# One plain chunk in place of two at the head of each up projection

**Profiler page.** The page is one execution under the profiler, slowest core; times in us unless marked ns, Lnnn a source line. Parts: engine busy times, 40 slices in busy tenths (PEclk is TensorE's granted clock), DMA queues, the critical chain, the costliest instruction groups (busy, mean ns, idle before and its releaser), DMA issues.

```text
span 2215.6 us, 32419 instructions
## 1 busy us (share of the span) xinstructions
PE 2203.4 (99%) x13130; PEld 1910.7 (86%) x13130; DVE 1624.1 (73%) x2428; ACT 1141.1 (52%) x1843; POOL 0.2 (0%) x4
## 2 busy tenths in 40 slices
PE   9999999999999999999999999999999999999999
PEld 7777899999778999998899888998987767898997
DVE  5755978787676969697777796776764777786774
ACT  5755644444475634355534563543555886543542
POOL 0000000000000000000000000000000000000000
PEclk9999999999999999999999999999999999999999
DMA  4222223232322223232311222222232112232222
GB/s 153 79 86 77 95 96 110 90 115 70 108 94 83 96 96 104 97 115 67 130 66 59 79 106 101 96 99 106 78 126 76 58 58 76 96 112 98 96 92 99
DMA packets 37300, 206.94 MB, mean 93 GB/s; under 512 B 4256, under 2 KB 4768, under 8 KB 17824
## 3 DMA queue, kind: packets, MB, share of 16 engines
q1 hardware_dynamic: 34560, 199.17, 25.6%
q10 hardware_dynamic: 2592, 5.70, 0.8%
HBM read 202.76 MB, written 2.10 MB: 92 GB/s over the span
## 4 chain that ended last, share of the span: by engine, by line
PE 93%; DVE 4%; ACT 2%; issue 1%; DMA 0%; ACTq 0%; DVEq 0%
PE ps L985 30%; PE ps L346 18%; PE ps L348 18%; PE ps L347 18%; PE ps L1508 2%; PE ps L2708 1%; PE ps L1563 1%; PE ps L1532 1%; DVE low_w L422 1%; PE ps L2239 1%; PE ps L1558 1%; ACT high_w L401 1%; PE ps L2727 1%; PE ps L1524 1%; PE ps L1214 1%
## 5 line engine op out<-in xcount | busy, mean ns | idle before, releaser
L422 DVE TENSOR_TENSOR low_w<-raw_w,high_w 128x2048 fp32r<-128x2048 f32 (+4 forms) x211 | 420.2, 1993 | 101.5 <-ACT high_w L401 101.3
L401 ACT ACTIVATE high_w<-raw_w 128x2048 fp32r<-128x2048 f32 (+4 forms) x211 | 352.1, 1670 | 147.7 <-DMA raw_w<-in_w_m_dn 93.8
L346 PE MATMUL ps<-ffn_hidh,high_w 128*128 128x512 f32 x864 | 336.6, 390 | 0.1
L347 PE MATMUL ps<-ffn_hidl,high_w 128*128 128x512 f32 x864 | 336.3, 389 | 0.0
L348 PE MATMUL ps<-ffn_hidh,low_w 128*128 128x512 f32 x864 | 336.1, 389 | 0.0
L985 PE MATMUL ps<-forms_th,forms_s 128*128 128x256 f32 x816 | 231.0, 283 | 1.9 <-ACT forms_kept L1031 1.9
L985 PE MATMUL ps<-xh,high_w 128*128 128x256 f32 x816 | 230.9, 283 | 0.0
L985 PE MATMUL ps<-xl,high_w 128*128 128x256 f32 x816 | 230.9, 283 | 0.0
L985 PE MATMUL ps<-xh,low_w 128*128 128x256 f32 x816 | 230.9, 283 | 0.0
L985 PE MATMUL ps<-forms_th,form_lows_s 128*128 128x256 f32 x816 | 230.9, 283 | 0.0
L985 PE MATMUL ps<-form_lows_t,forms_s 128*128 128x256 f32 x816 | 230.9, 283 | 0.0
(11 more groups left out here) (348 smaller groups left out, 4552.2 us busy)
## 6 DMA issues: line engine op xcount, KB each, us to landing
raw_w<-in_w_f_gu SPq DMA_DIRECT2D x44, 1024.0 KB, 4.8
raw_w<-in_w_m_up SPq DMA_DIRECT2D x32, 1024.0 KB, 4.8
raw_w<-in_w_m_dn SPq DMA_DIRECT2D x24, 1024.0 KB, 4.8
raw_w<-in_w_f_dn SPq DMA_DIRECT2D x8, 1024.0 KB, 4.8
raw_w<-in_w_m_dn SPq DMA_DIRECT2D x16, 512.0 KB, 3.4
raw_w<-in_w_b_qk SPq DMA_DIRECT2D x8, 1024.0 KB, 4.8
raw_w<-in_w_f_dn SPq DMA_DIRECT2D x8, 896.0 KB, 4.6
raw_w<-in_w_f_dn SPq DMA_DIRECT2D x16, 448.0 KB, 3.2
```

What stands on the lines that cost most here:

```text
L346: pe.matmul(out, sh, mh, start=start, stop=False)
L347: pe.matmul(out, sh, ml, start=False, stop=False)
L401: act.activation(wh[slot][:, 0:elems], raw[slot][:, 0:elems], ACT.Copy).then_inc(w_rounded, 1)
L422: dve.tensor_tensor(wl[slot][:, 0:elems], raw[slot][:, 0:elems], wh[slot][:, 0:elems].bitcast(F32), ALU.subtract).then_inc(w_split, 1)
```

**Starting point.**

| what | before |
|---|---|
| median of 3 runs | 2218.63 us (2217.88 to 2218.88) |
| profiled execution | 2217.73 us, span 2215.6 us |
| TensorE (PE) busy | 2203.4 us, 99% |
| VectorE (DVE) busy | 1624.1 us, 73% |
| ScalarE (ACT) busy | 1141.1 us, 52% |
| chain that ended last | PE 93%, DVE 4%, ACT 2%, issue 1% |
| TensorE clock granted | 1.00 over the span |

**Reference program.**

```python
def _swiglu(h, w_gate_up, w_down):            # first block, layers 0 and 1
    gu = h @ w_gate_up
    gate, up = gu[..., :D_FF], gu[..., D_FF:]
    return (jax.nn.silu(gate) * up) @ w_down

def sqrelu_mlp(xn, w1, w2):                   # second block, layers 0 and 1
    return jnp.square(jax.nn.relu(xn @ w1)) @ w2

h = h + _swiglu(_rmsnorm(h, ffn_norm[layer]), f_w_gate_up[layer], f_w_down[layer])
h = h + sqrelu_mlp(rms_norm(h, mlp_norm[layer]), mlp_w1[layer], mlp_w2[layer])
```

**Patch.** At the head of each of the four up projections, one chunk instead of two is plain, so four chunks go from the plain form to the formed one. The first formed chunk is now the next but one behind the mixer's last output chunk. Behind that output chunk VectorE makes the sums of this weight chunk where it split the weights of the second plain chunk, and ScalarE rounds those sums where it rounded those weights. In the plain chunk ScalarE rounds the weights of the first formed chunk and then the sums of the one after it.

```diff
@@ -172,7 +172,7 @@
-    PLAIN = 2
+    PLAIN = 1
@@ -862,9 +862,11 @@   (resid_act)
                 fold_act(act, F, n)
             if F and n == end and not F.inner and not forms:
                 sums_high(act, F)
-            round_weights(act, c + 2)
             if forms and n == end:
+                round_sums(act, c + 2)
                 sums_high(act, F)
+            else:
+                round_weights(act, c + 2)
             if n and forms:
                 forms_gain(act, F, n - 1)
                 forms_high(act, F, n - 1)
@@ -908,9 +910,11 @@   (resid_dve)
             fold_dve(dve, F, n)
             if n == end and not F.inner and not forms:
                 sums_low(dve, F)
-            split_weights(dve, c + 2)
             if n == end and forms:
+                sum_weights(dve, c + 2)
                 sums_low(dve, F)
+            else:
+                split_weights(dve, c + 2)
             if n and forms:
                 forms_dve(dve, F, n - 1)
@@ -1072,10 +1076,8 @@   (up_act)
                     square(n - 1)
                     rounded(n - 1)
                     rounded(n - 1, 1)
-                if n < U.plain - 1:
-                    round_weights(act, c + 2)
-                else:
-                    round_sums(act, c + 2)
+                round_weights(act, c + 1)
+                round_sums(act, c + 2)
             elif n and n == U.plain:
                 keep(act, U, c, 0)
                 keep(act, U, c, 1)
```

**Estimate beforehand.** TensorE, 99% busy, was taken to bound the kernel. Per head 7.1 + 2.3 + 0.9 - 0.84 = 9.5 us, over four heads 38 us slower, gave 2256.5 us, between 2241 and 2271, with chance 0.91 of slower.

**Outcome.** Change in run time: +2.0%.

| what | before | after |
|---|---|---|
| median | 2218.53 us (2217.88 to 2218.88, 4 runs) | 2263.11 us (2262.91 to 2263.71, 4 runs) |
| ratio | | 1.0202 (95% interval 1.019 to 1.0214) |
| span of the profiled execution | 2215.6 us | 2261.1 us |

The change made the kernel 44.6 us slower, 2.0%. The forecast was 2256.5 us, between 2241 and 2271.

A forecast was written before the change was run, and what follows sets the result against it.

The forecast's parts named there:

- The saving: At each head, turning a plain chunk (10.89 us) into a seven-product chunk (about 10.05 us) saves 0.84 us, 3.3 us in all.
- The wait for the input sums: Ahead of each head's first seven-product chunk, TensorE idles 7.1 us for the last remainder of the input sums, at about 244.7 us.
- The wait for the weights: At each head's second product, TensorE loses another 2.3 us until the chunk's own weights, rounded behind the norm's root, are split.
- the second seven-product chunk keeps its present short stall: At each head, the stall at the second seven-product chunk was to stay as before; no added time was counted.
- The wait at the fourth product of the first seven-product chunk: About 0.9 us lost per head, as that product's evacuation queues behind the rounding of the next sums.
- The other side: Without the split, sums and weights are ready at 237.62, only the matmul saving remains: 2215.3 us; chances 0.06 faster, 0.03 within 0.2%.

**Why the prediction was right.**

**The main cause.** The second plain chunk (48 matmuls, 10.9 us) was the time in which VectorE and ScalarE finished what the first seven-product chunk reads: the sums of the input and the chunk's own weights, each rounded to a high part with the rest as a low part. Without it TensorE stands idle 7.5 us (238.45 to 245.95 us at the first of four heads) for the last low part of the input sums, and then for the weights. With the last two steps of the input sums left out alone, the kernel took 2240.8 us in place of 2263.1; with the weights rounded ahead of the norm's root as well, 2226.4 us, 0.4% above the kernel before. In the kernel with two plain chunks the omission of the two steps brought nothing clear of noise (2216.5 against 2218.3 us). So some 36 of the 45 us go with these two waits, and one hides part of the other: the omission alone brought 22 us, the earlier weights alone 6, both together 36.

**The saving: right in kind, never seen in the sum.** A seven-product chunk was put 0.84 us below a plain one, from 84 matmuls spaced 0.12 us. At full clock that spacing is in the trace after too, but the saving is less than a tenth of what one head loses.

**The wait for the input sums: predicted 7.1 us, measured 7.5 us.** The forecast had the last low part of the input sums at 244.7 us, where TensorE now wants it at 237.6; it came at 245.0, less the 0.83 us by which this execution ran late. The reason given, ScalarE's rounding of the weight sums ahead of what VectorE waits for, holds: with that rounding put back behind the last gains of the input, the low part came about 2 us earlier and the kernel took 2255.1 us.

**The wait for the weights: predicted 2.3 us.** The forecast had ScalarE round them behind the norm's root, so that they are split 2.3 us after the first product ends. With the clock kept up by matmuls that nothing needs, the wait is 2.1 us; in the changed kernel the profile shows 0.7 us, because the first product itself ran at half clock and used up the rest. Rounding the weights ahead of the root, and nothing else, took this wait away and brought the kernel to 2256.7 us.

**The clock: no term, and it needed almost none.** After the wait the granted clock was 0.50 (1.2 GHz) and matmuls of 256 columns started every 0.21 us in place of 0.12, about 9 us of stretched work over the four heads (12 matmuls at each head and some 23 more at two, 0.09 us each). With 30 idle matmuls put into each wait the mean clock was 0.998, and the kernel still took 2261.3 us: the wait for the weights grew from 2.8 to 7.8 us in its place. The Trainium skill, "TensorE: Matmul & The Clock Gate", section "Back-to-back issue gap", gives an isolated matmul of N columns a gap of N / 1.2 ns when the array is cold and of N / 2.4 + 2.5 ns when it is warm, by which the estimates for 256 columns are 213 and 109 ns. The stream of weight loads and matmuls in this trace agrees with the first (0.21 us at half clock) and is slower than the second (0.12 us at full clock).

**The step that was mis-sized** is "the second seven-product chunk keeps its present short stall". Two of the four heads, those of the squared ReLU, had no such stall before: TensorE's waits for evacuations (ScalarE copying a partial product away before TensorE may go on) were 1.9 us in two places in all, both at the SwiGLU heads. With the clock kept up by idle matmuls, the second seven-product chunk at the fourth head starts 1.6 us later than the spacing of its matmuls asks (in the changed kernel slower matmuls ahead of it use up most of that):

```profile
1944.38 0.39 PE L989 MATMUL ps<-forms_th,forms_s 128*128 128x256 f32 x1 [1.46 <-ACT forms_kept L1038]
```

At the first head the stall grew as well, from 1.1 us before to 1.7 us in the changed kernel. The wait at the fourth product of the first seven-product chunk, forecast at 0.9 us, measured 0.7. The terms at the fourth head are then 7.5 + 2.1 + 0.7 + 1.6 - 0.84 = 11.1 us, where 9.5 were forecast, and that head cost 11.5 us in that run. The four heads cost 10.3, 11.3, 11.6 and 11.4 us in the changed kernel, 44.6 us in all, against a forecast of 38 us. The second head was 1 us dearer than the first because of the clock: there the half clock held on through the second and the third product, and with the clock kept up that head cost 10.3 us.

**The other side.** That sums and weights might be ready when the plain chunk ends did not come about: VectorE dropped the 2.29 us split, but the chain goes back and forth between VectorE and ScalarE and waited 1.35, 0.54 and 1.12 us at its turns. With ScalarE's rounding of the weight sums put back behind the last gains, the first two of these waits went and the low part came 1.4 us earlier than in the kernel before, where 6.7 us were needed.

**What to carry to other kernels.**

Before work is taken off the busiest engine, ask what the other engines finish under its cover: slack of 4.2 us under 10.9 us of work means that 6.7 us of it show when the work goes, against 0.84 us saved. Price such a change by the last semaphore of the chain that feeds the first new instruction, and then by the next chain behind it, since taking one wait away uncovers the other. The Trainium skill, "Perfetto Trace Analysis", section "Optimization Strategy", says to find the gaps of the limiting engine and what ends them; here the kernel before had no gap at this place, and what mattered was how long before its use each input was ready.

**What the runs showed of the hardware.**

The granted clock of TensorE fell from 1.00 to 0.50 (1.2 GHz) at each of the four heads where TensorE stood idle for 7.3 us (the changed kernel), for 5.3 us (with ScalarE's early rounding undone) or for 3.8 us (with the last two steps of the input sums left out). With the first wait filled by matmuls, a wait of 1.9 us was left behind 12 matmuls at full pace: after it the clock fell at two of the four heads (mean 0.58 over 4.0 us and 0.62 over 4.5 us) and stayed at 1.00 at the other two. The time spent at the lower clock is no measure of what the clock costs: about 9 us of stretched matmuls were worth 1 us, because the next inputs were late in any case.
